# Evicting four MLP projections between the norm's squares at the crossing from the mixers to the MLP

### What is the reference?

```python
def _residual(x, mix, p):
    x = x + _rmsnorm(mix, p['g_post_mix'])
    f = jnp.square(jax.nn.relu(_rmsnorm(x, p['g_pre_mlp']) @ p['w_ff1'])) @ p['w_ff2']
    return x + _rmsnorm(f, p['g_post_mlp'])

def _rmsnorm(x, g):
    xf = x.astype(jnp.float32)
    y = xf * lax.rsqrt(jnp.mean(xf * xf, axis=-1, keepdims=True) + EPS)
    return (y * g.astype(jnp.float32)).astype(x.dtype)
```

### What does the change do?

At the crossing from the mixers to the MLP (`post == "post_mix"`, once in each layer), the steps that evict the first four ff1 projections of half 0 stand between the squares of half 1 of the second norm: units 0 and 1 ahead of the second square, unit 2 ahead of the third, unit 3 ahead of the fourth. They stood behind the fourth square. The two evictions left, the mean-square matmul and the tokens keep their places. A `hold` covers the stretch, with a `free` behind the last sum. The other crossing keeps the old order. The steps keep their order on PE and on DVE.

```diff
                 plan.extend([(l, ("rstd", post, 1)), (l, ("norm", post, 1, 0)), (l, ("free",)), (l, ("square", pre, 1, 0))])
-                crossed(1, 1)
-                plan.append((l1, ("pair", units[0:2], 0, (l, post))))
-                crossed(1, 2)
-                crossed(1, 3)
-                plan.extend([(l, ("sums", pre, 1)), (l, ("free",))])
-                plan.extend([(l1, ("after", v, 0)) for v in units[0:2]])
+                if post == "post_mix":
+                    plan.append((l1, ("pair", units[0:2], 0, (l, post))))
+                    plan.extend([(l1, ("after", v, 0)) for v in units[0:2]])
+                    plan.append((l, ("hold",)))
+                    crossed(1, 1)
+                    plan.append((l1, ("half", units[2], 0)))
+                    crossed(1, 2)
+                    plan.append((l1, ("half", units[3], 0)))
+                    crossed(1, 3)
+                    plan.extend([(l, ("sums", pre, 1)), (l, ("free",)), (l, ("hold",))])
+                else:
+                    crossed(1, 1)
+                    plan.append((l1, ("pair", units[0:2], 0, (l, post))))
+                    crossed(1, 2)
+                    crossed(1, 3)
+                    plan.extend([(l, ("sums", pre, 1)), (l, ("free",))])
+                    plan.extend([(l1, ("after", v, 0)) for v in units[0:2]])
                 for i, u in enumerate(units[2:], 2):
+                    if post == "post_mix" and i < 4:
+                        continue
                     if i == LAP - 3:
                         plan.append((l, ("hold",)))
                     if i == LAP - 2:
```

### What did one profiled run look like?

The page is one execution under the profiler, slowest core; times in us unless marked ns, Lnnn a source line. Parts: engine busy times, 40 slices in busy tenths (PEclk is TensorE's granted clock), DMA queues, the critical chain, the costliest instruction groups (busy, mean ns, idle before and its releaser), DMA issues.

```text
span 2341.6 us, 41355 instructions
## 1 busy us (share of the span) xinstructions
PE 2299.3 (98%) x17536; PEld 2173.7 (93%) x17536; DVE 917.3 (39%) x1877; ACT 997.4 (43%) x1895; POOL 935.1 (40%) x598
## 2 busy tenths in 40 slices
PE   7999999999999999999999999999999999999997
PEld 7999978889899899999999999788999999999997
DVE  6566455543514401000575664555344152000014
ACT  4444334433555642432344444334345555423312
POOL 2222224344665354544412223144455644545532
PEclk9999999999999999999999999999999999999999
DMA  5122221112224122222321223211222241222222
GB/s 193 53 66 62 87 68 57 53 59 76 64 82 149 64 89 82 90 82 72 117 88 53 71 62 97 62 55 55 64 64 67 86 166 49 88 83 90 84 81 75
DMA packets 59368, 187.71 MB, mean 80 GB/s; under 512 B 8048, under 2 KB 17104, under 8 KB 58672
## 3 DMA queue, kind: packets, MB, share of 16 engines
q1 hardware_dynamic: 50960, 169.09, 22.7%
q10 hardware_dynamic: 8224, 15.97, 1.9%
HBM read 170.87 MB, written 10.89 MB: 78 GB/s over the span
## 4 chain that ended last, share of the span: by engine, by line
PE 92%; DVE 5%; ACT 2%; issue 1%; POOL 0%; DMA 0%; SPq 0%; DVEq 0%; ACTq 0%
PE dense L897 43%; PE att L897 30%; PE att L972 2%; PE att L1192 1%; PE att L1112 1%; PE att L1049 1%; PE dense L926 1%; PE att L1132 1%; PE att L1230 1%; PE att L1053 1%; PE att L1035 1%; PE att L1156 1%; PE att L1265 1%; PE att L1136 1%; PE att L926 1%
## 5 line engine op out<-in xcount | busy, mean ns | idle before, releaser
L2243 POOL TENSOR_TENSOR wlo<-wraw,whi 128x1024 fp32r<-128x1024 f32 x245 | 587.8, 2406 | 592.4 <-ACT whi L1317 592.4
L897 PE MATMUL dense<-h_hi,whi 128*128 128x280 f32 x1888 | 556.6, 295 | 1.2 <-ACT hid_raw L1376 0.9
L897 PE MATMUL dense<-h_lo,whi 128*128 128x280 f32 x1888 | 550.4, 292 | 0.0
L897 PE MATMUL dense<-h_hi,wlo 128*128 128x280 f32 x1888 | 549.3, 291 | 0.0
L1317 ACT ACTIVATE whi<-wraw 128x1024 fp32r<-128x1024 f32 x302 | 314.8, 1050 | 268.4 <-DMA wraw<-in_w 266.6
L897 PEld LDWEIGHTS dense<-h_hi,whi 128*128 128x128 f32 x1888 | 355.0, 188 | 14.6 <-issue 9.4
L897 PEld LDWEIGHTS dense<-h_hi,wlo 128*128 128x128 f32 x1888 | 354.5, 188 | 0.5
L897 PEld LDWEIGHTS dense<-h_lo,whi 128*128 128x128 f32 x1888 | 354.8, 188 | 0.0
L897 PE MATMUL att<-h_hi,whi 128*128 128x280 f32 x1024 | 299.3, 292 | 0.4 <-issue 0.4
L897 PE MATMUL att<-h_lo,whi 128*128 128x280 f32 x1024 | 298.4, 291 | 0.0
L897 PE MATMUL att<-h_hi,wlo 128*128 128x280 f32 x1024 | 297.8, 291 | 0.0
(11 more groups left out here) (361 smaller groups left out, 4624.4 us busy)
## 6 DMA issues: line engine op xcount, KB each, us to landing
wraw<-in_w SPq DMA_DIRECT2D x302, 512.0 KB, 3.5
x_spill<-x ACTq DMA_DIRECT2D x2, 2240.0 KB, 6.9
x<-x_spill ACTq DMA_DIRECT2D x2, 2240.0 KB, 12.3
k_cat<-k_rope SPq DMA_DIRECT2D x16, 212.0 KB, 3.4
x<-in_x SPq DMA_DIRECT2D x4, 560.0 KB, 6.0
out_y_out<-x SPq DMA_DIRECT2D x4, 560.0 KB, 3.1
out_c_out<-ckv SPq DMA_DIRECT2D x2, 560.0 KB, 5.3
state<-in_state ACTq DMA_DIRECT2D x8, 128.0 KB, 2.1
```

Source lines behind the costliest of these rows:

```text
L897: mm = pe.matmul(bank(u, o, hf)[0:m, :], a[:, k, o * 128:o * 128 + m], b[:, k, H[hf]], start=(k == 0 and i == 0), stop=(k == kt - 1 and i ...
L2243: pool.tensor_tensor(wlo[slot][:, :], wraw[slot][:, :], whi[slot][:, :].bitcast(F32), ALU.subtract).then_inc(pool_done, st.done("pool", f" ...
```

### What were the times without the change?

| | |
|---|---|
| median of 3 executions | 2343.1 us (2342.99 to 2345.57) |
| the profiled execution | 2343.32 us, span 2341.6 us |
| PE busy | 2299.3 us, 98% of the span |
| ACT busy | 997.4 us, 43% |
| DVE busy | 917.3 us, 39% |
| POOL busy | 935.1 us, 40% |
| chain that ended last | PE 92%, DVE 5%, ACT 2%, issue 1% |
| mean granted TensorE clock | 0.997 of full speed |

### What happened to the run time?

The kernel needs nearly the same time, 0.23% less.

The changed kernel took 2339.21 us (median of 13 executions, 2338.56 to 2339.79) against 2345.29 us for the kernel before (13 executions, 2342.99 to 2345.97), a measured ratio of 0.9977 with a 95% interval of 0.9968 to 0.9985 (the two medians alone give 0.9974). The executions of the kernel before fall in two groups, five of 2342.99 to 2343.56 us and eight of 2344.83 to 2345.97 us, and its profiled execution, 2343.32 us, lies in the lower one. The profiled execution of the changed kernel took 2339.41 us, with a span of 2337.7 us.

A forecast was written before the change was run, and what follows sets the result against it. The prediction took TensorE to bound the kernel almost everywhere, but to wait at this crossing. Per crossing 3.4 - 1.2 + 0.9 = 3.1 us, for two 6.2 us, gave 2336.9 us, range 2332.8 to 2341.0.

The forecast's parts named there:

- 3.4 us of wait saved: Per crossing, TensorE's 3.43 us wait for half 1 of h ahead of the second projection pair nearly all goes.
- 1.2 given back to GpSimd: Per crossing, GpSimd's subtractions cost VectorE's norm steps 1.2 us (estimate), back as a longer wait ahead of the sixth projection.
- 0.9 of clock regained: Per crossing, half of the 1.7 us that the second pair loses at a granted clock of 0.79 is regained.
- The root can start about 3.7 us earlier: On ScalarE, with four evictions out from between fourth square and norm's root, the root starts about 3.7 us earlier.
- Most of each eviction hides in idle time of ScalarE between the squares: ScalarE idled 1.47 us ahead of the fourth square, waiting for VectorE; most of an eviction fits such a gap.
- The strongest way to end not faster: GpSimd delays VectorE by 2.5 us or more, clock falls anyway: about 2342 us; chances: within 0.2% 0.2, slower 0.04.

### Why was the prediction right?

The main cause of the gain is ScalarE's gap, and it is shown. In the kernel before, the norm's root waited behind four evictions, and TensorE stood still for 3.43 us. With only the squaring of these four evictions left out of the kernel before, and no step put elsewhere, the root came 1.64 us earlier, TensorE's wait shrank by 1.62 us, and the kernel took 2339.92 us. The change clears all four evictions out of the gap, and the wait is gone. Both crossings together became 5.54 us shorter by the traces (3.11 in the first layer, 2.43 in the second), and the median fell from 2345.29 to 2339.21 us, 6.1 us. The forecast was 6.2 us off a median of 2343.1, so 2336.9 us. The measured time lies 2.3 us above that and inside the range of 2332.8 to 2341.0; the kernel before itself came out 2.2 us higher in 13 executions than in the first three. That the drop of the medians comes within 0.2 us of the forecast is in part luck: the crossings, the only place that the forecast was about, show 5.54 us and not 6.2.

For one crossing the forecast added up 3.4 us of wait saved, 1.2 given back to GpSimd and 0.9 of clock regained. In the first layer these came out at 3.58 (from the mean-square matmul to the pair, 7.94 to 4.36 us), 1.51 (from the crossing's start to the mean-square matmul, 15.26 to 16.77) and 1.04 (the pair, 8.09 to 7.05), which make the 3.11. The second layer missed by the clock alone.

Step by step:

- *The root can start about 3.7 us earlier, and the wait of 3.43 us vanishes.* The wait did vanish. In the first layer the root now starts 0.02 us behind the mean-square matmul, where it started 3.72 behind it (784.30 to 788.02).
- *Most of each eviction hides in idle time of ScalarE between the squares.* It did. After the change ScalarE still idled 0.24 us ahead of the third square and 0.79 us ahead of the fourth, each time for VectorE. ScalarE never made a square late.
- *GpSimd's subtractions delay VectorE's norm steps, by an estimated 1.2 us (three of four, 0.4 us each).* The count was right and the size a little low: three of four, by 0.54, 0.41 and 0.55 us, 1.50 in all. TensorE's wait ahead of the mean-square matmul grew by the same 1.50 us, from 0.44 to 1.94. The forecast put this wait ahead of the sixth projection; it stands one matmul earlier, because the sum that VectorE delivers late feeds the mean-square matmul first. With GpSimd's subtractions held in the changed kernel until VectorE was through, and ScalarE's evictions left where the change puts them, the wait was 0.45 us and the kernel took 2333.84 us. So the time given back is GpSimd's doing and not ScalarE's. The Trainium skill says in "SBUF — State Buffer", section "SBUF: two separate sides", that VectorE steps with two SBUF inputs and GpSimd steps that read SBUF take a shared pair of ports in turn, each for a whole instruction. The trace agrees in the main: VectorE's three steps grew by 0.54, 0.41 and 0.55 us where 0.72, 0.54 and 0.75 us of GpSimd's subtraction were left, and where VectorE was first, with 0.68 us left, GpSimd's own subtraction grew by 0.52, from 0.79 to 1.31 us. Each grew by 0.13 to 0.20 us less than what was left of the other.
- *The clock lost 1.7 us in the pair, and half of it, 0.9 us, comes back.* This term was mis-sized in both factors, and they cancelled in part. With TensorE kept busy through the wait by unused matmuls in the kernel before, the kernel took 2342.08 us and the pair 7.10 us at full clock, not the 6.4 that the forecast took for it. VectorE's and ScalarE's steps for the tokens pace it there: the chain that ended last runs over them for the first 3.8 us of the pair and only then over TensorE. So the clock was worth 0.97 us in the first layer's crossing and 0.84 in the second's. In the first layer all of that came back. In the second the clock fell all the same, in another place: behind the wait of 1.92 us the sixth projection began at the lower of the two clock levels (granted clock 0.50 in its first 1.73 us, 0.68 over all of it) and took 4.44 us, against 3.18 in the first layer. The pair behind it ran at full clock and found its tokens ready, in 6.36 us against 7.05. These two make 0.57 us more than in the first layer. With a second crossing that was 0.13 us shorter in the kernel before, that is nearly all of why it gave 2.43 us and not 3.11.
- *The strongest way to end not faster*, GpSimd's work delaying VectorE by 2.5 us or more with the clock falling all the same, came half true in the second layer: 1.5 us of delay and a fallen clock still left 2.43 us of gain.

### What carries over to other kernels?

Where an engine waits for a short chain that runs over a busy helper engine, list what the helper does between the chain's steps, and move what nobody waits for into the helper's own idle time, ahead of the step and not behind it. Then follow what the moved work triggers on the next engine: here 1.5 of the 5.0 us that the first layer's crossing could give were lost because GpSimd's follow-up work moved along with the evictions, and one more wait on GpSimd, until VectorE was through, gave them back. A TensorE stall is priced here as its length plus the slower clock behind it, but the clock's part is bounded by what paces the work there at full clock: with the wait filled by unused matmuls the pair took 7.10 us at full clock, not the 6.36 that it took where its tokens lay ready.

### What did the runs show of the hardware?

Pauses of almost the same length ended differently. In the changed kernel TensorE waited 1.94 us in the first layer's crossing and 1.92 in the second's, behind the same work; the granted clock stayed at 1.00 in the first and was 0.68 over the projection behind the second. With the squaring of four evictions left out of the kernel before, the waits of 1.81 and 1.78 us ended the same way: 1.00 in the first layer's pair, 0.79 in the second's. After the waits of 3.43 and 3.44 us in the kernel before it fell in both (0.79 in either pair). With GpSimd's subtractions held back in the changed kernel, where every wait of the crossing was 0.45 us or less, it fell in neither. What decides in between is not settled by these runs.
